# Moving the phase, sine and normalisation steps of a fused decoder layer to other blocks

## The edit

The four phase steps of both quarters of an iteration now stand in blocks 10 to 13, two quarters in each block, where before quarter 2k stood in blocks 1 to 4 and quarter 2k+1 in blocks 5 to 8 of iteration k. The sines and stores of quarters 0 and 1 move from blocks 5 and 9 of iteration 0 to blocks 1 and 3 of iteration 1, those of quarters 2 and 3 from blocks 5 and 9 of iteration 1 to blocks 1 and 3 of iteration 2. Of the first half's normalisation, m = 0 to 3 stay, and m = 4 to 7 each come two blocks later.

```diff
-    PHASE_STEPS = {(q // 2, 1 + 4 * (q % 2) + step): (q, step) for q in range(4) for step in range(4)}
-    PHASE_SINES = {(q // 2, 5 + 4 * (q % 2)): q for q in range(4)}
+    PHASE_STEPS = {(pair, 10 + step): [(2 * pair, step), (2 * pair + 1, step)] for pair in range(2) for step in range(4)}
+    PHASE_SINES = {(q // 2 + 1, 1 + 2 * (q % 2)): q for q in range(4)}
 
     def phases_step(e, it, bi):
-        if (it, bi) in PHASE_STEPS:
-            q, step = PHASE_STEPS[it, bi]
+        for q, step in PHASE_STEPS.get((it, bi), ()):
             if (q, step) == (1, 0):
                 for i in range(4):
                     e.wait_ge(d_uls[i], 32)
...
-    NORM_LN = {(2, 5): (0,), (2, 7): (1,), (2, 9): (2,), (2, 11): (3,), (2, 13): (4,), (2, 15): (5,), (3, 1): (6,),
-               (3, 3): (7,), (5, 5): (0,), (5, 7): (1,), (5, 9): (2,), (5, 11): (3,), (5, 13): (4,), (5, 15): (5,)}
+    NORM_LN = {(2, 5): (0,), (2, 7): (1,), (2, 9): (2,), (2, 11): (3,), (2, 15): (4,), (3, 1): (5,), (3, 3): (6,),
+               (3, 5): (7,), (5, 5): (0,), (5, 7): (1,), (5, 9): (2,), (5, 11): (3,), (5, 13): (4,), (5, 15): (5,)}
```

## What the kernel has to compute

```python
q, k = apply_rope(q, pos), apply_rope(k, pos)
for g, (window, dilation) in enumerate(((128, 1), (512, 4), (2048, 16))):
    o_g, lse_g = dilated_group_attention(q[:, :, g], k[:, :, g], v[:, :, g], window, dilation)
wts = softmax(stack(lses), axis=0)
attn = sum(wts[..., None] * stack(outs), axis=0)     # the normalisation steps
_, states = associative_scan(combine, (a_seq, bu))   # SSM; the phase steps make the turning
                                                     # factors (sines, cosines) of its chunks
h = layer_norm(DN_ALPHA * x + mixer(x))
x = layer_norm(DN_ALPHA * h + swiglu(h))
```

## Where the time went without the edit

| | before |
|---|---|
| median of 3 runs | 1251.24 us |
| the profiled execution | 1254.63 us |
| span of its slowest core, shown by the profile | 1253.1 us |
| busy: TensorE / VectorE / ScalarE / GpSimd | 92% / 56% / 32% / 25% |
| q and k blocks of iterations 0, 1, 2 | about 131 to 172, 194 to 238, 257 to 298 us |
| stores to escr: issued at | 149.5, 169.1, 217.8, 234.8 us |
| the same: time to landing | 20.5, 12.2, 38.0, 34.1 us |
| longest wait of TensorE between 300 and 640 us | 10.6 us, for GH<-gtb |

### Profiler output for the unedited kernel

The page is one execution under the profiler, slowest core; times in us unless marked ns, Lnnn a source line. Parts: engine busy times, 40 slices in busy tenths (PEclk is TensorE's granted clock), DMA queues, the critical chain, the costliest instruction groups (busy, mean ns, idle before and its releaser), DMA issues.

```text
span 1253.1 us, 20786 instructions; the slowest of 8 cores (1236.0 to 1253.1 us)
## 1 busy us (share of the span) xinstructions
PE 1157.6 (92%) x7496; PEld 595.2 (48%) x7496; DVE 695.9 (56%) x980; ACT 396.9 (32%) x532; POOL 309.8 (25%) x324
## 2 busy tenths in 40 slices
PE   4799889898999966779999999999999999999997
PEld 3564464555556533434444444444444444444443
DVE  5797957777776739955254646563621341153125
ACT  4562343334523234554225253341111111101110
POOL 4303634355454423303216163230000000000000
PEclk9899999999999978989999999999999999999999
DMA  9936989998696988668336338975274136226002
GB/s 158 195 101 154 120 149 124 133 147 105 93 99 93 112 179 268 212 247 280 108 101 218 113 133 238 256 245 176 84 255 165 50 131 223 101 67 235 35 18 84
DMA packets 53811, 188.21 MB, mean 150 GB/s; under 512 B 6256, under 2 KB 21360, under 8 KB 44400
## 3 DMA queue, kind: packets, MB, share of 16 engines
q1 hardware_dynamic: 40256, 120.78, 29.9%
q0 software_dynamic: 10288, 53.51, 29.0%
q10 hardware_dynamic: 3168, 12.58, 2.6%
HBM read 197.39 MB, written 58.18 MB: 204 GB/s over the span
## 4 chain that ended last, share of the span: by engine, by line
PE 75%; DMA 9%; DVE 7%; issue 4%; ACT 3%; POOL 1%; DVEq 0%; ACTq 0%; SPq 0%; POOLq 0%
PE ps L1145 24%; PE ps L1166 12%; PE ps L834 7%; PE ps L1070 7%; PE ps L885 6%; PE ps L1112 4%; DMA gtb<-w_gate 4%; PE ps L940 2%; PE ps L1085 2%; PE ps L1080 2%; PE ps L852 2%; DMA GH<-gtb 2%; DMA glog<-GS 2%; PE ps L871 2%; PE ps L1055 1%
## 5 line engine op out<-in xcount | busy, mean ns | idle before, releaser
L1145 PE MATMUL ps<-xT,WF 128*128 128x512 bf16 x1408 | 304.7, 379 | 0.0
L1145 PEld LDWEIGHTS ps<-xT,WF 128*128 128x128 bf16 x1408 | 137.7, 98 | 165.6
L834 PE MATMUL ps<-xT,WB 128*128 128x512 bf16 x768 | 180.0, 381 | 10.6 <-DVE RC L355 5.0
L753 DVE TENSOR_TENSOR AT<-ps,SG 128x512 bf16<-128x512 f32 x88 | 60.9, 692 | 208.9 <-PE ps L1145 204.2
L1166 PE MATMUL ps<-Wdn,AT 128*128 128x512 bf16 x704 | 152.6, 379 | 0.0
L1505 POOL TENSOR_SCALAR_AFFINE_SELECT PB<-PB 128x512 bf16<-128x512 bf16 x150 | 100.8, 691 | 135.3 <-ACT PB L1213 135.2
L1389 ACT ACTIVATE SG<-ps 128x512 f32<-128x512 f32 x88 | 52.6, 597 | 225.8 <-PE ps L1145 222.3
L1213 ACT ACTIVATE PB<-ps 128x1024 bf16<-128x1024 f32 (+1 forms) x96 | 80.1, 834 | 129.8 <-PE ps L852 128.3
L834 PEld LDWEIGHTS ps<-xT,WB 128*128 128x128 bf16 x768 | 70.7, 98 | 91.5 <-issue 19.7
L1166 PEld LDWEIGHTS ps<-Wdn,AT 128*128 128x128 bf16 x704 | 68.8, 98 | 83.1 <-issue 0.2
L885 PE MATMUL ps<-WB,xT 128*128 128x256 bf16 x768 | 99.2, 287 | 5.7 <-issue 3.4
(11 more groups left out here) (162 smaller groups left out, 1407.9 us busy)
## 6 DMA issues: line engine op xcount, KB each, us to landing
WF<-ffb SPq DMA_DIRECT2D x44, 1024.0 KB, 9.1
WG<-gtb SPq DMA_DIRECT2D x24, 512.0 KB, 4.3
ffb<-w_ff POOLq DMA_DIRECT2D x11, 1024.0 KB, 47.6
hscr<-HT ACTq DMA_DIRECT2D x16, 512.0 KB, 6.9
XJ<-hscr SPq DMA_DIRECT2D x16, 512.0 KB, 5.2
WB<-w_qkv POOLq DMA_DIRECT2D x5, 1536.0 KB, 14.4
out<-PRE SPq DMA_DIRECT2D x15, 512.0 KB, 2.7
XJ<-x POOLq DMA_DIRECT2D x12, 512.0 KB, 3.6
```

Of the source, the lines that this page charges most:

```text
L753: e.tensor_tensor(out=AT[:, f, :], in0=PS[1 + 2 * (f % 2)], in1=SG[:], op=ALU.mult).then_inc(v_at, 1)
L834: ins = e.matmul(PS[bank], lhsT=WB[it % 2][:, kt, off:off + 128], rhs=xT[:, kt, tc * 512:(tc + 1) * 512], start=(kt == 0), stop=(kt == NKT ...
L1145: ins = e.matmul(PS[2 * (f % 2) + which], lhsT=WF[kk % NWS][:, kt, which, (f % 2) * 128:(f % 2) * 128 + 128], rhs=xT[:, kt, qt * 512:(qt + ...
```

## Expected

VectorE was taken as the tight engine in the q and k blocks of iterations 0 and 1, with the gain bounded by TensorE's idle time. Sum: 1251 - 5 (net gain) + 14 (store wait) = 1260 us, range 1246 to 1273.

## Timing with the edit

Slower: a run takes 3.0% more time than it did.

The changed kernel takes 1287.37 us (median of 4 runs, 1286.1 to 1288.34) against 1250.76 us for the kernel before. The ratio is 1.0296, with a 95% interval from 1.0276 to 1.0317: some 37 us slower. The prediction was 1260 us, with a range up to 1273 us. The profiled execution took 1288.34 us, and the span of its slowest core is 1286.8 us, against 1253.1 us.

The account below looks back on a forecast made before the run.

Parts of the forecast that it names:

- The direction: Whole kernel: slower than before, given a chance of 0.65; faster 0.22, within 0.3% 0.13.
- The wait before the first normalisation product: Product m = 0, iteration 2: VectorE waits about 17 us for the fourth store; loss about 14 us, range 0 to 25.
- The gain: q and k blocks of iterations 0 and 1: moved phase steps save 6 to 8 us, net about 5 us.
- The sines that come back in iteration 2: Blocks 1 and 3 of the next iterations, among them iteration 2: returned sines cost 2 to 3 us.
- nothing later gives the stalls back: After the wait: gate copies are issued in iteration 4 and TensorE already waits for them, so the loss stays.
- Moving the normalisation steps m = 4 to 7: First half's normalisation, m = 4 to 7 moved: worth under 1 us either way.

## Looking back

### Why the prediction was wrong

The direction and one of the two mechanisms were right, the size was not: 1260 us was forecast, 1287.37 us measured, and the range ended at 1273 us.

**The main cause.** The change issues the four 768 KB stores of the phase tiles right behind several megabytes of weight copies, and it leaves little time between a store and the next writer of the same bytes. The stores then take 26.4 to 48.9 us to land, and VectorE, whose next instruction writes the bytes that they still read, stands still twice, 22.3 and 32.9 us, on the slowest core. TensorE loses 19.2 and 32.5 us of that. The gains of the moved steps pay for the first wait and not for the second: over all 8 cores iterations 0 and 1 together took 130.6 us before and 130.5 us after, iteration 2 64.8 and 94.6 us. With the sines and stores put ahead of the copies, at the end of the iteration in which the steps run, both waits vanish and the kernel is at 0.9975 of the kernel before, where the change as it is stands at 1.0296.

**The wait before the first normalisation product.** Its presence was predicted from the shared address of attnT and the phase tiles, and it was there. Mis-sized was its term: I took 27 us for the landing, the median of the four stores before, less 10 us of distance, so 17 us of waiting, of which TensorE was to cover 2 to 3 us: 14 us of loss. The distance was right, but the store took 42.3 us, the wait was 32.9 us, and TensorE lost 32.5 us of that, so it covered 0.4 us. The median was the wrong row to take. The same transfer took from 12.2 to 38.0 us before the change; the third and fourth store took 38.0 and 34.1 us even then, and cost nothing because the product came 43.8 us after the issue of the fourth. What sets the time is what stands beside the store: with iteration 2's copies moved to block 8 that store landed in 4.3 us. In the changed kernel it is issued some 10 us behind four copies of 1024 KB each. The last of these lands 51.6 us after its issue, at about 314 us, and so does the store.

**The other wait was missed altogether.** The prediction speaks of one new wait. The first step of quarters 2 and 3 also waits until the store of the quarter two before it, from the same tile, has landed. Before the change the stores of quarters 0 and 1 had been issued 53 and 49 us ahead of those steps (149.5 to 202.1 us, 169.1 to 217.9 us); now quarter 1's store (193.6 us) and the step that rewrites ECB1 (ready at 220.4 us) are 27 us apart, and the store needs 48.9 us. This is the 22.3 us wait. The statement was in the function that the diff calls, and I had read the distance for one tile reuse only.

**The gain was larger than estimated.** I gave 6 to 8 us for both iterations together, from the idle time of TensorE in 20 us stretches, and about 5 us net of the sines. Iteration 0 alone gained 12.4 us. The rows of iteration 0, first the kernel before, then the changed one (stretch, length, busy us of TensorE with its matmuls in brackets, of its weight loads, VectorE, ScalarE and GpSimd; then the granted clock, the DMA share and GB/s):

```profile
128.80:194.60 65.80, 57.49 (x603) 36.75 (x595) 43.90 (x63) 28.77 (x34) 33.94 (x44) 0.95 0.89 134
```

```profile
127.70:181.10 53.40, 53.38 (x608) 34.86 (x597) 41.14 (x63) 20.30 (x24) 34.99 (x45) 1.00 0.91 130
```

TensorE was idle for 65.8 - 57.5 = 8.3 us, and is idle for 0.0 us now; and its busy time for the same work fell by 4.1 us, while the granted clock rose from 0.95 to 1.00 of 2.4 GHz. By the ratio of the clocks alone it would have fallen to 57.5 x 0.95 = 54.6 us, so the clock explains about 3 us of it; the rest is not explained. I had bounded the gain by idle time and left out what the busy time gives back with a better clock, and I had not counted that the two sine breaks leave iteration 0 too. In iteration 1 the gain is hidden by the first wait. With the copies of both iterations moved away the wait was gone; the iteration on core 0, before, in the changed kernel, and with the copies moved:

```profile
195.13:260.11 64.98, 59.11 (x454) 33.13 (x453) 46.46 (x66) 22.60 (x34) 26.28 (x30) 0.97 0.99 129
```

```profile
181.18:258.49 77.31, 58.50 (x448) 33.33 (x452) 45.55 (x66) 22.48 (x34) 25.66 (x30) 0.89 0.89 126
```

```profile
181.48:238.51 57.03, 56.87 (x453) 32.53 (x452) 46.69 (x66) 22.48 (x34) 25.48 (x30) 1.00 0.87 136
```

So the moved steps are worth some 12 us in iteration 0 and 8 us in iteration 1, 20 us and not 6 to 8, and the first wait takes all of it. The sines that come back in iteration 2 were priced at 2 to 3 us. With iteration 2's copies moved to block 8, and so without the second wait, that iteration took 65.7 us on the mean of 8 cores, against 64.8 us before: about 1 us.

**What held.** I had said that nothing later gives the stalls back. From iteration 4 to the end the 8 cores took 860.9 us before and 861.0 us after on the mean, and the long wait for the gate weights stayed near its old size (9.1 us, against 10.6 us). Moving the normalisation steps m = 4 to 7 was called worth under 1 us: alone, in the kernel before, it measured 1.0007 (0.9991 to 1.0023). In the changed kernel iteration 3 took 62.1 us with those steps back and 66.7 us without, on the mean of 8 cores. About 1 us of that is the extra work of VectorE; the rest lies on cores where TensorE waited for nothing that the profile shows, and whether the shift brings that about stays open. So this term may be some 4 us too small in combination, of the 37 us in all.

**Rivals that fell.** If the crowding of eight steps into four blocks, or the sines in early blocks, had made the loss, iteration 1 would have stayed long without the wait. With quarters 0 and 1 put back it took 57.9 us on the mean of 8 cores, and with the copies moved 57.6 us, against 77.1 us in the changed kernel. Sines among the exponentials are not free everywhere, though: at the end of iterations 0 and 1 they made iteration 0 61.0 us, against 53.4 us in the changed kernel. With quarters 0 and 1 put back the total nevertheless stayed at a ratio of 1.0249 (1286.45 us): iteration 0 loses its 12 us again, and the one wait that is left grows to 35 to 40 us, for a reason that stays open.

### What to carry to other kernels

When a step moves that frees or rewrites a buffer, list every wait on that buffer's transfers, tile by tile, with the time between the issue and the next writer before and after the move; one of two such waits is easily missed. For the landing, don't take a median over the trace: look at what is queued at the new time of issue, since the same 768 KB store took from 4.3 to 48.9 us here. And if a small transfer is waited for soon, issue it ahead of the bulk copies, not behind them.

### What the runs showed of the hardware

**A small transfer is slowed by large packets beside it, turn by turn.** The changed kernel's DMA queues from 282 to 292 us, while the fourth 768 KB store is under way (packets, MB, share of the 16 engines' time; q0 carries GpSimd's copies, q10 ScalarE's stores):

```profile
q0 software_dynamic: 48, 1.05, 94.0%
q10 hardware_dynamic: 48, 0.29, 7.3%
```

Both queues move 48 packets, and the copies' packets take 94.0% of the time. Of the two queues' packets every second one is the store's, and it still gets only 7.3% of the engines: its packets are the smaller ones (0.29 MB in 48, against 1.05 MB in 48). In the kernel before, the store that landed in 12.2 us had mostly the small packets of the kscr transfers beside it (169 to 181.5 us, q1):

```profile
q1 hardware_dynamic: 1915, 0.87, 40.9%
q0 software_dynamic: 71, 0.45, 29.8%
q10 hardware_dynamic: 147, 0.79, 18.2%
```

The Trainium skill, page "DMA: Bandwidth & Descriptors", section "Queues, rings and completion order", says that each DMA engine goes round among its queues packet by packet. The 48 to 48 packets agree with it. The same page of the Trainium skill, section "Rules for kernel authors", says that issuing from different engines does not help bandwidth, as all transfers share the same DMA engines. The stores here come from ScalarE's queue and the copies from GpSimd's, and the 42.3 against 4.3 us agree with that.

**The clock falls in such a wait, and rises again behind it.** In the changed kernel, from 290 to 310 us, with TensorE idle, the granted clock is 0.50 (1.2 GHz). TensorE starts again at 317.9 us, and from 310 to 330 us the mean clock is 0.70 (the first number behind the brackets):

```profile
310.00:330.00 20.00, 10.87 (x79) 5.21 (x80) 14.79 (x19) 3.31 (x4) 7.61 (x8) 0.70 0.04 16
```

**Sines between exponentials cost two table loads.** With the sines moved to the end of iteration 0, ScalarE's timeline shows a load of 1.28 us before three sines of some 0.6 us each, and another of 1.28 us before the next exponential: a break of 4.8 us. The Trainium skill, page "ScalarE: Activation LUTs", section "What ACT_TABLE_LOAD costs", measures about 1283 ns for the load; the trace agrees.
